# State space outputs by pairs between attention units, and the first gate product in the last turn

**Profile.** One profiled execution on the slowest core, in us unless ns is written; L12 is line 12 of the kernel. 1 busy time (PEld: TensorE's weight loads), 2 busy tenths in 40 slices (PEclk: granted clock), 3 DMA queues, 4 the chain that ended last, 5 costly groups with the idle time before them and its releaser, 6 DMA issues. The chain is left out here.

```text
span 2324.6 us, 40838 instructions
## 1 busy us (share of the span) xinstructions
PE 2164.2 (93%) x13673; PEld 1867.7 (80%) x13673; DVE 1128.8 (49%) x3352; ACT 809.8 (35%) x1573; POOL 611.8 (26%) x1047
## 2 busy tenths in 40 slices
PE   7789999999988879999899899999999999999992
PEld 7668889889776668888687688988888898888881
DVE  4843663664453153212557555555555555555544
ACT  4223552543332233111443033333333333333334
POOL 7146663000021100000101033333333333333330
PEclk8999999999985589999999899999999999999996
DMA  4212112112226112110342699999999999999995
GB/s 151 86 45 69 42 47 72 58 53 69 61 51 123 50 54 59 50 41 18 118 145 73 241 293 311 310 307 306 311 309 312 310 315 311 309 312 309 311 290 167
DMA packets 181794, 399.31 MB, mean 172 GB/s; under 512 B 25902, under 2 KB 109958, under 8 KB 164438
## 3 DMA queue, kind: packets, MB, share of 16 engines
q1 hardware_dynamic: 149872, 311.75, 38.2%
q0 software_dynamic: 31680, 86.52, 16.7%
q10 hardware_dynamic: 166, 0.05, 0.0%
HBM read 331.85 MB, written 66.42 MB: 171 GB/s over the span
## 5 line engine op out<-in xcount | busy, mean ns | idle before, releaser
L2441 PE MATMUL ps_gu<-xe,w_raw 128*128 128x160 f32 x4224 | 591.9, 301 | 0.0
L2441 PEld LDWEIGHTS ps_gu<-xe,w_raw 128*128 128x128 f32 x4224 | 577.7, 191 | 0.2
L2480 ACT ACTIVATE w_hi<-w_raw 128x1024 fp32r<-128x1024 f32 x132 | 132.3, 1049 | 299.4 <-DMA w_raw<-in_exp_w_down 299.4
L2523 DVE TENSOR_TENSOR w_lo<-w_raw,w_hi 128x1024 fp32r<-128x1024 f32 x132 | 155.8, 1221 | 152.7 <-ACT w_hi L2480 152.7
L2405 POOL DMA_INDIRECT scr_acc<-y_rest,out_idx x66 | 106.3, 1610 | 466.2 <-ACT y_rest L2500 466.2
L1078 ACT ACTIVATE w_raw_first<-w_raw_first,o_stage 128x128 f32<-128x128 f32 (+1 forms) x192 | 86.3, 449 | 232.7 <-DVE o_stage L1034 231.7
L2405 POOL DMA_INDIRECT scr_acc<-y_main,out_idx x66 | 105.2, 1593 | 98.6 <-ACT y_main L2503 96.2
L2503 ACT ACTIVATE y_main<-ps_ye,gate 128x512 f32<-128x512 f32 x132 | 90.9, 688 | 113.2 <-PE ps_ye L84 113.2
L1736 DVE TENSOR_TENSOR e_idx_f<-ps_xt,e_neg_slot 128x2 f32<-128x2 f32 x64 | 10.2, 160 | 216.3 <-PE ps_xt L1727 216.1
L1717 DVE TENSOR_SCALAR e_sel<-e_slots,e_place 128x256 bf16<-128x256 bf16 x536 | 110.6, 280 | 0.0
L82 PE MATMUL ps_ye<-w_hi,e_h_hi 128*128 128x512 f32 x264 | 110.5, 419 | 0.0
(11 more groups left out here) (431 smaller groups left out, 5004.9 us busy)
## 6 DMA issues: line engine op xcount, KB each, us to landing
w_raw<-in_exp_w_gate SPq DMA_DIRECT2D x66, 1024.0 KB, 7.6
w_raw<-in_exp_w_up SPq DMA_DIRECT2D x66, 1024.0 KB, 7.4
w_raw<-in_exp_w_down SPq DMA_DIRECT2D x66, 1024.0 KB, 8.4
w_raw_first<-in_w_in SPq DMA_DIRECT2D x24, 512.0 KB, 4.5
v_w_raw<-in_w_in SPq DMA_DIRECT2D x48, 256.0 KB, 2.7
merged<-in_x SPq DMA_DIRECT2D x14, 512.0 KB, 4.6
scr_att<-o_stage SPq DMA_DIRECT2D x16, 264.0 KB, 2.9
att_prev<-scr_att SPq DMA_DIRECT2D x16, 264.0 KB, 3.3
```

Of the source, the lines that this page charges most:

```text
L2441: ins = pe.matmul(ps_gu[:, 2 * w + c, 0:CAP], w3(raw[j][w])[:, k, P * c:P * c + P], xT[:, k, :], start=(k == 0), stop=(k == KD - 1))
L2480: act.activation(piece_of(hi[j], piece), piece_of(raw[j][DOWN], piece), ACT.Copy).then_inc(hi_made, 1)
L2523: tt(piece_of(lo[j], piece), piece_of(raw[j][DOWN], piece), piece_of(hi[j], piece).bitcast(F32), ALU.subtract).then_inc(lo_made, 1)
```

**Timings so far.**

| what | value |
|---|---|
| time, median of 3 (lowest to highest) | 2325.94 us (2325.22 to 2326.77) |
| time of the profiled execution | 2326.63 us |
| its span in the trace | 2324.6 us |
| PE, DVE, ACT, POOL busy | 93%, 49%, 35%, 26% of the span |
| granted PE clock, in 40 slices of 58.1 us | full or nearly (0.8 and 0.9) but for 0.5 in the 13th and 14th (697 to 814 us) |
| state space output on PE | first matmul at 715.7 us, last at 801.9 us |
| third group's units begin | 596.7 us |

**Reference program.**

```python
u, q, k, v, g_ssm, g_attn = jnp.split(x @ w_in + b_in, SPLIT_POINTS, axis=-1)
# state space branch: 32 groups of 16 channels, 64 complex states each
y = jnp.real(jnp.einsum('blgp,gcp->blgc', states, c)) + d_skip * ug
y = jax.nn.gelu(y.reshape(B, L, 512))
y = y * jax.nn.sigmoid(y @ w_glu)
y_ssm = y @ w_br_ssm
# attention: three groups of 8 heads, merged by their softmax denominators
merged = jax.nn.sigmoid(g_ssm) * y_ssm + jax.nn.sigmoid(g_attn) * (y_attn @ w_br_attn)
```

**Patch.**

- The operator of the states is laid out in DRAM early (two groups of channels in one block-diagonal pair of 256 columns, zeros stored beside it), and the operator of the inputs is expanded in DRAM during the first attention group. A pair's operators, 384 KB, are loaded into one of two slots of a buffer that the value weights have left.
- The 32 groups become 16 pairs, placed at 16 units of all four turns of the third group. A pair writes half of the PSUM bank of a unit's output and is copied out by DVE.
- The first gate's product is cut into eight steps, in the last eight units of the last turn, and the GLU's weights are split there too. In the tail the second gate's product is interleaved with the transposition.
- Rows of the tail's tiles are in order of slots, so that writes of the transposition are contiguous; the gates' products are read and written with a stride of eight instead. The head transpositions are reordered.

```diff
-        tile = lambda t, s: t[:, :, s:L:NT]
+        tile = lambda t, s: t[:, :, P * s:P * s + P]
+        by_slot = lambda row, h: row.rearrange("p (t s) -> p s t", s=NT)[:, 4 * h:4 * h + 4, :]
+        PAIR_AT = (7, 15, 19, 23, 27, 31, 33, 36, 38, 41, 44, 46, 49, 51, 53, 55)
...
-                if h == TURNS - 1 and u >= 2:
-                    pe_s5(pe, range(2 * (u - 2), 2 * (u - 1)) if u < 14 else range(4 * (u - 8), 4 * (u - 7)))
+                if g == NG - 1 and w - GU * g in PAIR_AT:
+                    pe_s5(pe, PAIR_AT.index(w - GU * g))
+                if h == TURNS - 1 and u >= 8:
+                    pe_first_gate(pe, u - 8)
...
+        def sp_load_op(sp, p):
+
+            if p == 0:
+                sp.wait_ge(kop_made, 16 * T)
+            if p >= 2:
+                sp.wait_ge(s5_done, p - 1)
+            slot = s5_op[:, p % 2, :]
+            sp.dma_start(slot[:, 0:2 * P].rearrange("p (g x) -> p g x", g=2), scr["k_op"][:, 2 * p:2 * p + 2, :]).then_inc(ld_op[p % 2], 16)
+            sp.dma_start(slot[:, 2 * P:6 * P].rearrange("p (r x) -> p r x", r=2),
+                         scr["c_op"].rearrange("p (r a) x -> p r a x", r=2)[:, :, p, :]).then_inc(ld_op[p % 2], 16)
+
+        def pe_s5(pe, p):
+
+            w = GU * (NG - 1) + PAIR_AT[p] - 2
+            pe.wait_ge(ld_op[p % 2], 32 * (p // 2 + 1))
+            pe.wait_ge(o_evac, w - 1)
...
+            slot, out = s5_op[:, p % 2, :], ps_o[:, w % 2, 2 * P:4 * P]
+            for part in range(2):
+                pe.matmul(out, keep["states"][:, part, p, 0:NCH], slot[:, 2 * P * (part + 1):2 * P * (part + 2)],
+                          start=(part == 0), stop=False, skip_group_check=True)
+            for g2 in range(2):
+                g = 2 * p + g2
+                ins = pe.matmul(out[:, P * g2:P * g2 + P], y_raw[:, P * g:P * g + P], slot[:, P * g2:P * g2 + P],
+                                start=False, stop=(g2 == 1), skip_group_check=True)
+            ins.then_inc(s5_done, 1)
+
+        def dve_s5(dve, p):
+            w = GU * (NG - 1) + PAIR_AT[p] - 2
+            dve.wait_ge(s5_done, p + 1)
+            dve.wait_ge(o_ready, w + 1)
+            dve.tensor_copy(y_raw[:, 2 * P * p:2 * P * p + 2 * P], ps_o[:, w % 2, 2 * P:4 * P]).then_inc(s5_evac, 1)
...
+        def pe_first_gate(pe, k):
+
+            if k == 0:
+                pe.wait_ge(lo_made[0], 1)
+            for h in range(2):
+                ins = mm3(pe, bank(BANK[0] + h), hi[0][:, k, :], lo[0][:, k, :], xT_hi[:, k, half(h)], xT_lo[:, k, half(h)], k == 0, k == KD - 1)
...
         def pe_tail(pe):
-            pe.wait_ge(lo_made[0], 1)
-            pe.wait_ge(s5_evac, SSM_G // 4)
-            for h in range(2):
-                pe_product(pe, 0, h)
-            pe.wait_ge(m_ready, GU * NG)
-            for s in range(NT):
...
-            pe_product(pe, 1, 0)
-            pe.wait_ge(glu_lo_made, 1)
+            for k in range(KD):
+                for h in range(2):
+                    ins = mm3(pe, bank(BANK[1] + h), hi[1][:, k, :], lo[1][:, k, :], xT_hi[:, k, half(h)], xT_lo[:, k, half(h)], k == 0, k == KD - 1)
...
+                if k >= 1:
+                    pe_turn_slot(pe, k - 1)
+            pe_turn_slot(pe, NT - 1)
+            pe.wait_ge(glu_lo_made, 4)
...
-                if n in (1, 3):
-                    pe_turn_heads(pe, n // 2)
-            pe_turn_heads(pe, 2)
-            pe_product(pe, 1, 1)
-            pe_turn_heads(pe, 3)
+                if n == 1:
+                    pe_turn_heads(pe, 0)
             pe.wait_ge(lo_made[2], 1)
-            pe.wait_ge(y2_split, 8)
             pe.wait_ge(z_sig, 8)
             for h in range(2):
+                pe.wait_ge(y2_split, 4 * h + 4)
                 pe_product(pe, 2, h)
+                pe_turn_heads(pe, h + 1)
+            pe_turn_heads(pe, 3)
```

More of the change, by code:

```diff
@@ L326, in mixer_input @@
         wt_stage = a.sb("wt_stage", [P, 2, 2, P])
-        zeros = a.sb("k_zeros", [SSM_C, (T - 1) * SSM_C])
+        zeros = a.sb("k_zeros", [P, P])
         d_row = a.sb("d_row", [SSM_C, SSM_G, SSM_C])
@@ L425, in _ @@
                 first.load(sp)
+                sp.wait_ge(zero_ready, 1)
+                sp.dma_start(scr["k_pad"][:, :, 0:KP0], zeros[0:SSM_C, 0:KP0].unsqueeze(1).broadcast_to((SSM_C, SSM_G, KP0))).then_inc(stored, 16)
+                for g2 in range(2):
+                    rows = slice(64 * g2, 64 * g2 + 64)
+                    sp.dma_start(scr["c_op"][rows, :, P * (1 - g2):P * (1 - g2) + P], zeros[rows, :].unsqueeze(1).broadcast_to((64, 2 * PAIRS, P))
+                                 ).then_inc(stored, 16)
                 sp.wait_ge(cpow_ready, 1)
-                sp.dma_start(scr["c_pow"], c_pow[:, :, :, :, :].rearrange("p a b c d -> p (a b c d)")).then_inc(stored, 16)
-                sp.wait_ge(zero_ready, 1)
-                sp.dma_start(scr["k_pad"][:, :, 0:KP0], zeros[:, :].unsqueeze(1).broadcast_to((SSM_C, SSM_G, KP0))).then_inc(stored, 16)
+                for g2 in range(2):
+                    rows = slice(64 * g2, 64 * g2 + 64)
+                    sp.dma_start(scr["c_op"][rows, :, P * g2:P * g2 + P],
+                                 c_pow[rows, :, :, 1:T + 1, :].rearrange("p r a t c -> p (r a) (t c)")).then_inc(stored, 16)
                 sp.wait_ge(kd_ready, 1)
                 sp.dma_start(scr["k_pad"][:, :, KP0:KP0 + P], k_resp[:, :, :]).then_inc(first.k_pad_stored, 16)
-                sp.wait_ge(stored, 32)
+                sp.wait_ge(stored, 16 * 5)
             @block.gpsimd
@@ L656, in __init__ @@
             self.sig = t.sb("m_sig", [P, 2, L])
-            gs = both("m_gs", KD)
+            ba = both("m_ba", 4)
+            b_raw = t.sb("m_b_raw", [P, 2, 4, P])
             t.sb("late_gap", [P, 96])
             gs_raw = t.sb("m_gs_raw", [P, KD, P])
-            bs, ba = both("m_bs", 4), both("m_ba", 4)
-            b_raw = t.sb("m_b_raw", [P, 2, 4, P])
+            bs = both("m_bs", 4)
+            gs = both("m_gs", KD)
             ga_raw = t.sb("m_ga_raw", [P, KD, P])
-            self.y2, self.ya = both("y2", 4, L), both("ya", 4, L)
+            self.y2 = both("y2", 4, L)
+            ya_hi = t.sb("ya_hi", [P, 4, L], F32R)
             ga = both("m_ga", KD)
+            self.ya = [ya_hi, t.sb("ya_lo", [P, 4, L], F32R)]
             self.bias = t.sb("m_bias", [P, 2])
@@ L669, in __init__ @@
         self.glu_hi = self.at(nc, 70016, "glu_hi", [P, 4, SSM_W], F32R)
[L670 to L674, removed]
+        self.glu_lo = self.at(nc, 78208, "glu_lo", [P, 4, SSM_W], F32R)
+        raw = [self.at(nc, 63872, "glu_raw", [P, 3, SSM_W]), self.at(nc, 94592, "glu_raw_last", [P, 1, SSM_W])]
+        self.glu_raw = [raw[k // 3][:, k % 3, :] for k in range(4)]
         self.prev = self.at(nc, 96640, "att_prev", [P, 2, NT // 2, NG - 1, 2 * ROW])
@@ L732, in attention @@
             a.sem("mg_" + n) for n in ("shift", "exp", "wts", "o_used", "y_ready", "wts_chain", "parts_chain"))
-        ld_c, ld_k = ([a.sem(f"ld_{n}{j}") for j in range(2)] for n in ("cpow", "kop"))
+        ld_op, kop_made = [a.sem("ld_op0"), a.sem("ld_op1")], a.sem("kop_made")
         s5_done, s5_evac = a.sem("s5_done"), a.sem("s5_evac")
@@ L736, in attention @@
         HALVES = 2 * HP
+        s5_op = first.v_raw[:, :, :].rearrange("p a b -> p (a b)").rearrange("p (j n) -> p j n", j=2)
+        PAIR_AT = (7, 15, 19, 23, 27, 31, 33, 36, 38, 41, 44, 46, 49, 51, 53, 55)
+        LATE = 16 * (HP - 1)
         ident = cst["ident"]
@@ L984, in pe_values @@
                 pe.wait_ge(o_evac, w - 1)
+            if w - GU * (NG - 1) in PAIR_AT:
+                pe.wait_ge(s5_evac, PAIR_AT.index(w - GU * (NG - 1)) + 1)
             blocks = [block_before(g, blk), blk] if has_before(g, blk) else [blk]
@@ L1058, in dve_units @@
                     dve_values(dve, w - 2)
+                if g == NG - 1 and w - GU * g in PAIR_AT:
+                    dve_s5(dve, PAIR_AT.index(w - GU * g))
                 n, at = divmod(w - GU * (NG - 1) - 9, 8)
@@ L1070, in dve_units @@
                         dve_split(dve, 2 * h + 4)
+                    if u == 9 and h + 2 == TURNS:
+                        split_lo(dve, 0, 1)
+                if own and h + 1 == TURNS and u in (11, 12, 13, 14):
+                    dve_glu(dve, u - 11)
+                if own and h + 1 == TURNS and u == 15:
+                    split_lo(dve, 1, 1)
                 if own and h % HP == HP - 1 and h + 1 < TURNS and u in (5, 8):
@@ L1094, in act_units @@
                     act_exp(act, w)
-                if own and h == TURNS - 1 and (u in (4, 6, 8, 10, 12, 14, 15)):
-                    act_s5(act, (u - 4) // 2 if u < 15 else 6)
                 if w - 1 >= GU * g and (w - 1) % 2 == 0:
@@ L1108, in act_units @@
                         act_split(act, 2 * h + 4)
+                    if u == 8 and h + 2 == TURNS:
+                        act.wait_ge(proj_done, 4 * (TURNS - 1) + 2)
+                        split_hi(act, 0, 1)
```

(165 more changed lines are left out.)

**After the run.** The edit saved 3.6% of the run time.

The changed kernel takes 2242.27 us (median of 4, 2238.76 to 2246.67) where the kernel before takes 2326.36 us (median of 4): a ratio of 0.9644, 95% interval 0.9633 to 0.9656, or 84 us less. The forecast was 2260 us, 2246 to 2286: the direction was right, the gain a quarter larger than forecast.

A forecast was written before the change was run, and what follows sets the result against it. PE at the lower clock was taken to set the pace between 714 and 803 us. Gains of 51 us from the turns and 15 us in the tail gave 2326 - 51 - 15 = 2260 us, range 2246 to 2286.

The forecast's parts named there:

- those turns end 14 us later: Third group's earlier turns: twelve pairs add 22 us at full clock, idle time takes about 8, so they end 14 us later.
- The pairs' cost: State space pairs in the third group: 1.9 us each at full clock, half the old row; twelve are 22 us.
- The last turn: Third group: four pairs 7.5 us, first gate 10.7, own units some 15; 33 us in place of about 98.
- The smaller miss: Units without filler: the clock falls again there; called likelier than late operators, no size or separate chance given.
- The tail: 803 to 890 us, PE idle for 17: about 72 us instead of 87, 15 us gained.
- The contiguous writes: Tail: contiguous writes shorten DVE's copies; no separate size, within the 15 us gain.
- The hiding of the transposition: Tail: the second gate's product hides the transposition; no separate size, within the 15 us gain.
- The danger of late operators: Sixteen pairs: each exposing a 7.2 us landing stops attention, 115 us lost against 66 gained, 2375 us; slower overall had chance 0.04.

**Why the prediction was right in direction and too small.**

**The main cause of the gain: the state space output left the last turn of attention.** There it had PE at the lower clock, 0.50 throughout, and the last sixteen units took 81.2 us from the first to the last score. After the change they take 28.2 us. A kernel with the pairs but without three other parts (early loads, gate pieces in the last turn, slot order) is 46 us faster than before, of 84 for the whole change. By its trace the last turn is 63.6 us shorter in it, the turns ahead are 12.2 us longer for the pairs that they took, and the tail with the loop behind it is not shorter at all (318.8 us against 317.3). Taking the gate's pieces, the slot order or the early loads away from the changed kernel costs 9.3, 11.9 and 21.7 us.

**The step that failed: "those turns end 14 us later".** The prediction took the idle time of the earlier turns (7.5 of the 34 us from 655 to 689 us, clock 0.85) for room that pairs could fill: twelve pairs at 1.9 us, less 8 us of idle. But that idle time had a cause that the change removes. ACT stood for 18.9 us on three loads of query and key weights, and PE's units, whose exponentials are behind that wait, stood with it. The rewritten program of the transfers also issues these loads ahead of a store that waits for POOL's merge; the prediction passed over that part of the change. With that order alone the kernel before became 18 us faster (2307.54 us); with the loads put back behind the store the changed kernel became 21.7 us slower. The turns took 6 us less, not 14 more: 17.6 us less for the early loads, 11.5 more for the pairs. That is 20 us, against 18 us by which the gain was missed in all; the last turn (5 us too much) and the tail (6 us too little) nearly cancel.

Of ACT the Trainium skill, on its page "TensorE: Matmul & The Clock Gate", section "Architectural detail: the array is 16× 32×32, not 1× 128×128", says that its queue is strictly first in, first out. The waits agree: the exponentials behind a late weight load did not pass it.

**The pairs' cost came near by two errors.** Forecast were 14 us net for twelve pairs, 22 less 8 of idle; eleven cost 11.5 us. The idle time took up nothing: with the loads late in both kernels, the same units take 108.3 us without pairs and 120.0 with them, 11.6 us for the pairs. And the price was too high. 1.9 us was half of two old groups at the lower clock (3.74 us). In the new form a pair takes 2.66 us of PE even at the lower clock (706.36 to 709.02 us) and 1.38 us at the full one. These lines of PE's timeline of the kernel after are one at the full clock, from the states' product to the next transposition:

```profile
717.28 1.10 PE L1195 MATMUL ps_mixer<-v_w_raw,states 128*128 128x256 f32 x4
718.22 0.61 PE L1199 MATMUL ps_mixer<-v_w_raw,merged 128*128 128x128 f32 x4
718.66 0.27 PE L985 MATMUL ps_mixer<-ident,w_raw_first 128*128 128x128 f32 x1
```

So sixteen pairs at the full clock are 22 us of PE where the old form took 60. The two causes can be told apart by an estimate from the one pair at the lower clock: sixteen of those would be 43 us, so the form is worth about 17 us of PE and the clock about 21. Gone as well are the 12.2 us for which PE waited in that turn for the copy of every four groups on ACT.

**The last turn held up as a sum, partly by luck.** Forecast was 33 us in place of 98. From unit 45 of the third group's 64 to the last product with the values it was 99 us (705.0 to 804.3) and is 39 (697.9 to 737.2), 60 gained and not 65. The 5 us are a fault of the sum: its 98 us, up to 803, go back to 705, where unit 45 begins, but its 33 us hold four pairs, the gate and sixteen units, which is the turn from unit 48 on. Units 45 to 48 take 6.4 us in both kernels. From unit 48 the 33 us were met (32.8), but not by their terms: with the gate's product left to the tail the four pairs and the sixteen units alone took 29.4 us, where 22.5 were forecast, and the gate's pieces added 3.4 us and not 10.7. The smaller miss that the prediction named did occur: the clock was 0.50 from 704.3 to 709.0 us, right behind units 45 to 48, which have no piece of projection, and a stop of 2.4 us.

**The tail was close.** 15 us were forecast; what is left of the difference of the two profiled executions is about 21 us, 19 of them up to the mixer's last product. The contiguous writes were named without a price; the order of rows as a whole is worth 11.9 us. The hiding of the transposition behind the second gate's product is seen in the trace (PE's first wait of more than 0.4 us after the units is 2.9 us, for the last difference on DVE), but it has no run of its own, and the kernel that kept it without the slot order and the gate's pieces had a tail no shorter than before.

**The danger of late operators did not come.** Of the sixteen pairs PE waited for one, 1.2 us. The stores of the operators in DRAM are issued by 296.2 us, and the third group begins no later for them (595.7 us, 596.7 before); the next load into a slot was issued within 3.2 us of the end of the pair that used it.

**What to carry to other kernels.**

Before idle time is taken for room, read who ended it: here the waits named a transfer, and the transfer stood in its queue behind a store that waited for another engine. In a queue that works in order, a load with no condition belongs ahead of a store with one. Work that runs alone at the lower clock is worth moving between units that keep the engine busy: here that was the larger part of the gain. What stays in a turn of short units can be cheaper there than behind them: the gate's product in eight pieces among the last units saved 9.3 us.

**What the runs showed that was not expected.**

- A store with a stride of 32 bytes (eight float32) costs DVE 1.09 to 1.15 us for 128x512 (means of eight) and a contiguous one 0.68 to 0.69 us, from the same PSUM source, in the same kernel but for the order of rows. The Trainium skill, page "SBUF — State Buffer", section "Door 1: The DMA port swizzle (why `[64,N]` ≈ `[32,N]`)", says that SBUF has lines of 16 bytes and that an access that crosses to a new line pays; the copies agree in direction, each of these elements lying in another line.
- The same stride was moved to the gates' products, which went from 0.69 to about 1.2 us each, and it cost nothing to be seen: one turn of the loop, from a product with the attention branch's weights to the next, takes 33.45 us with it, and 33.45 us in the changed kernel with its rows back in order of tokens, where these products take 0.69 us again. Before the change a turn takes 32.98 us; the 0.47 us more, some 3 us over seven turns, have a cause that no run took apart.
